# Squares of the differential queries and keys: ScalarE from PSUM in place of GpSimd from the SBUF copy

### What is the reference?

```python
dq = _rope_partial(_rms(dq.reshape(B, S, DIFF_HEADS, 2, DIFF_DK), diff_q_norm[l]), d_cos, d_sin)
dk = _rope_partial(_rms(dk.reshape(B, S, DIFF_HEADS, 2, DIFF_DK), diff_k_norm[l]), d_cos, d_sin)
do = _diff_attention(dq, dk, dv.reshape(B, S, DIFF_HEADS, DIFF_DV), lam)
...
def _rms(x, w=None):
    xf = x.astype(jnp.float32)
    y = xf * lax.rsqrt(jnp.mean(xf * xf, axis=-1, keepdims=True) + EPS)
```

### Which lines change?

ScalarE, right behind its copy of a piece, squares the same PSUM bank into `SQ`. GpSimd's squares go, and only its powers stay. TensorE's waits for a free bank are now on the square rather than the copy.

```diff
 # diff_pe, project_qk
             if h > 0:
-                pe.wait_ge(K.d_raw, p)
+                pe.wait_ge(K.d_sqr, p)
                 if p % 2 == 0:
                     pe.wait_ge(K.d_vc, p // 2)
             elif p >= 4:
-                pe.wait_ge(K.d_raw, p - 3)
+                pe.wait_ge(K.d_sqr, p - 3)
 # diff_pe, project_v
             if h > 0:
-                pe.wait_ge(K.d_raw, 2 * v + 2)
+                pe.wait_ge(K.d_sqr, 2 * v + 2)
 # diff_pe, ahead of scores(0)
-    pe.wait_ge(K.d_raw, 8)
+    pe.wait_ge(K.d_sqr, 8)
 # diff_act, copy_qk
         if p >= 2:
             act.wait_ge(K.d_nrm, p - 1)
         act.activation(K.RAW[p % 2], ps[6 if p >= 8 else p % 4], AF.Copy).then_inc(K.d_raw, 1)
+        if p >= 1:
+            act.wait_ge(K.d_red, p)
+        act.activation(K.SQ, ps[6 if p >= 8 else p % 4], AF.Square).then_inc(K.d_sqr, 1)
 # diff_pool
-    def square(p):
-        pool.wait_ge(*own)
-        pool.wait_ge(K.d_raw, p + 1)
-        if p >= 1:
-            pool.wait_ge(K.d_red, p)
-        pool.tensor_tensor(K.SQ, K.RAW[p % 2], K.RAW[p % 2], ALU.mult).then_inc(K.d_sqr, 1)
-        return K.d_sqr, p + 1
...
     for p in range(8):
-        own = square(p)
-        if p >= 1:
-            own = power(p - 1)
-    own = power(7)
+        own = power(p)
     for C in range(33):
         h, c = divmod(C, 4)
-        if C < 28:
-            own = square(2 * C + 8)
...
         if C < 28:
             own = power(2 * C + 8)
-            own = square(2 * C + 9)
         if C < 32:
             own = end_power(2 * C)
```

### What does the profiler show before the change?

One profiled execution on the slowest core, in us unless ns is written; L12 is line 12 of the kernel. 1 busy time (PEld: TensorE's weight loads), 2 busy tenths in 40 slices (PEclk: granted clock), 3 DMA queues, 4 the chain that ended last, 5 costly groups with the idle time before them and its releaser, 6 DMA issues.

```text
span 2712.8 us, 46464 instructions; the slowest of 8 cores (2696.2 to 2712.8 us)
## 1 busy us (share of the span) xinstructions
PE 2455.7 (91%) x15408; PEld 1247.3 (46%) x15408; DVE 1379.6 (51%) x2971; ACT 980.6 (36%) x1518; POOL 502.6 (19%) x681
## 2 busy tenths in 40 slices
PE   3999999979999997997888888888999999999996
PEld 1444444334444443445666666543443454444442
DVE  1444455556556553215777777633473353443346
ACT  3311111334444443112767666741372151111113
POOL 1100000010110111004555555411350020000002
PEclk9999999989999998998999999989999999999998
DMA  8333201240321203221000000014303552233003
GB/s 203 46 47 51 45 8 27 78 93 1 47 31 18 32 1 47 41 41 25 14 14 14 10 10 10 9 40 62 56 9 62 113 103 37 44 47 47 9 1 125
DMA packets 87206, 116.51 MB, mean 43 GB/s; under 512 B 2880, under 2 KB 77632, under 8 KB 86976
## 3 DMA queue, kind: packets, MB, share of 16 engines
q0 software_dynamic: 76272, 76.58, 18.9%
q1 hardware_dynamic: 10704, 36.95, 4.0%
HBM read 173.33 MB, written 16.78 MB: 70 GB/s over the span
## 4 chain that ended last, share of the span: by engine, by line
PE 78%; DVE 10%; issue 5%; DMA 4%; ACT 2%; POOL 2%; DVEq 0%; ACTq 0%; POOLq 0%; SPq 0%
PE ps L304 11%; PE ps L311 11%; PE ps L327 11%; PE ps L836 8%; PE ps L575 8%; PE ps L569 6%; PE ps L831 4%; PE ps L1277 3%; PE ps L659 2%; PE ps L1200 2%; PE ps L1252 2%; DMA sb_slot<-ffn_u 2%; PE ps L1828 2%; PE ps L1184 1%; DVE sb_X L1470 1%
## 5 line engine op out<-in xcount | busy, mean ns | idle before, releaser
L369 ACT ACTIVATE sb_arena<-ps 128x512 f32<-128x512 f32 x176 | 104.8, 596 | 761.1 <-PE ps L304 761.1
L400 DVE TENSOR_TENSOR sb_arena<-sb_arena,ps 128x512 bf16<-128x512 f32 x176 | 121.0, 688 | 488.1 <-PE ps L311 480.0
L1368 ACT ACTIVATE sb_X<-ps 128x1024 bf16<-128x1024 f32 (+1 forms) x288 | 274.7, 975 | 111.2 <-PE ps L1277 106.4
L836 PE MATMUL ps<-sb_slot,sb_HT 128*128 128x512 bf16 x1024 | 244.5, 383 | 14.6 <-ACT sb_arena L927 7.7
L311 PE MATMUL ps<-sb_HT,sb_slot 128*128 128x512 bf16 x896 | 216.0, 385 | 13.7 <-DMA sb_slot<-ffn_u 13.7
L327 PE MATMUL ps<-sb_slot,sb_arena 128*128 128x512 bf16 x960 | 217.0, 381 | 4.9 <-DVE sb_X L407 4.7
L407 DVE SCALAR_TENSOR_TENSOR sb_X<-ps,sb_X 128x512 f32<-128x512 f32 x288 | 193.4, 687 | 29.1 <-PE ps L327 22.9
L304 PE MATMUL ps<-sb_HT,sb_slot 128*128 128x512 bf16 x768 | 190.0, 392 | 11.7 <-DMA sb_slot<-ffn_g 6.8
L569 PE MATMUL ps<-sb_HT,sb_slot 128*128 128x512 bf16 x768 | 187.5, 388 | 11.9 <-DMA sb_slot<-app_w 7.5
L575 PE MATMUL ps<-sb_arena,sb_slot 128*128 128x512 bf16 x768 | 185.5, 385 | 0.0
L1277 PE MATMUL ps<-sb_X 128*128 128x130 bf16 x2176 | 180.0, 225 | 3.8 <-DVE sb_arena L1456 1.9
(11 more groups left out here) (233 smaller groups left out, 3834.4 us busy)
## 6 DMA issues: line engine op xcount, KB each, us to landing
xs<-sb_X SPq DMA_DIRECT2D x4, 2048.0 KB, 7.6
sb_slot<-app_w POOLq DMA_DIRECT2D x16, 512.0 KB, 5.4
y<-sb_X SPq DMA_DIRECT2D x16, 512.0 KB, 2.8
sb_slot<-ffn_d POOLq DMA_DIRECT2D x7, 1024.0 KB, 15.0
sb_slot<-ffn_u POOLq DMA_DIRECT2D x6, 1024.0 KB, 12.8
sb_X<-x SPq DMA_DIRECT2D x3, 2048.0 KB, 28.7
sb_slot<-app_r POOLq DMA_DIRECT2D x8, 768.0 KB, 8.2
sb_slot<-diff POOLq DMA_DIRECT2D x8, 768.0 KB, 7.3
```

Of the source, the lines that this page charges most:

```text
L400: dve.tensor_tensor(K.AT[b % 2][:, c, :], K.SG[cnt % 2], K.ps[2 + cnt % 2], ALU.mult).then_inc(K.f_mul, 1)
L836: ins = pe.matmul(ps[bank], K.HT[:, k, ts_], w[:, k, :], start=k == 0, stop=k == 7)
L1368: act.activation(K.PT[s_ % 3][:, :, 0:n], K.ps2[s_ % 2][:, :, 0:n], AF.Exp, scale=0.125).then_inc(K.d_exp, 1)
```

### What were the times without the change?

| what | value |
| --- | --- |
| time, median of 3 runs | 2724.2 us |
| the profiled execution's own time | 2714.37 us |
| its span on the slowest core | 2712.8 us |
| busy over the span: PE, DVE, ACT, POOL | 91%, 51%, 36%, 19% |
| prologue of the differential stage, 1230 to 1280 us: PE, DVE, ACT, POOL busy; granted clock | 34.05, 29.95, 11.22, 23.10 us; 0.80 |
| steady part, 1280 to 1750 us: PE, DVE, ACT, POOL busy; granted clock | 406.66, 338.00, 331.58, 240.29 us; 0.98 |
| copy of a piece from PSUM, L1338, ScalarE, x64 | 592 / 597 / 606 ns (min, median, max) |
| square of a piece, L1553, GpSimd, x64 | 1038 / 1147 / 1567 ns |
| reduction of a piece's squares, L1418, VectorE, steady part | 679 ns |
| table loads of ScalarE (L209, L369, L589, L1137, L1140, L1143, L1368, L1884) | 1283 ns each, 13 in all |

### What was expected?

The prediction took an engine loop to bound the prologue and TensorE the steady part. Up to 22 us less 7 us gave net 15 us, with the prologue's 9 us 24 us: 2701 us, range 2683 to 2724.

### What happened to the run time?

Faster: a run takes 1.1% less time than it did.

The changed kernel takes 2691.9 us (median of 4 runs, 2683.9 to 2696.5), the kernel before in the same series 2721.5 us (median of 4 runs). The ratio is 0.989, with a 95% interval of 0.985 to 0.992. That is 29.6 us less.

The account below looks back on a forecast made before the run.

Parts of the forecast that it names:

- Block end 0.8 us shorter: Steady part: VectorE's block end gets 0.8 us shorter; TensorE waits 1.3 us a group behind it, so 28 groups give up to 22 us.
- Seven microseconds taken off: Steady part: a group's second ScalarE square delays exponentials where there is little slack, costing 7 us and leaving net 15 us.
- a loop of 3.3 us in place of 4.82: Prologue: the previous piece's power runs beside the square, loop about 3.3 us; six steps at 1.5 us give 9 us.
- The way to the other side: ScalarE's in-order square waits for VectorE's reduction, delaying exponentials; at 1 us a group beyond the gain, about 2750 us; slower at 0.10.
- The sum: Whole kernel: net 15 us from the steady part, 24 us with the prologue, giving 2701 us.

### Why was the prediction right, and where its sizes were off?

The main cause of the result: while GpSimd squared a piece, VectorE's instructions with two SBUF inputs were held until GpSimd had finished, and that lengthened the block end (VectorE's work on the attention results of a finished block), behind which stands the scale for which TensorE waits. Taking the squares off GpSimd gave 19.5 us of the stage's 31.0 us in this way. Putting a GpSimd square back that nobody waits for gave the full steady length again (514.7 us against 515.1 us before and 495.6 us after). Putting a GpSimd power of 8 columns there, which is longer (1.87 us on average), left it at 495.5 us. The Trainium skill, "GPSIMD Engine Reference", section "Key points", says that GpSimd shares its SBUF interfaces with VectorE and contends with instructions that are in a 2-port performance mode or have two SBUF inputs. The traces agree for two inputs: a pair of such instructions took 1.40 us beside a square and 0.61 us otherwise, while a reduction with one input took 0.68 us either way.

The other 11.5 us came from the prologue by another mechanism: the power of one piece stood behind the square of the next in GpSimd's queue. The long power put in front of it made the prologue 48.1 us against 44.0 us before and 32.5 us after, although VectorE was not held. Holding had a part here too: per piece VectorE waited 0.94 us for the power, and a product took 1.06 us in place of 0.22 us beside the square, one after the other, against 1.74 us gained. With the queue order alone mended, a piece would by these rows have gained about 0.9 us, an estimate that no run tests.

Point by point:

- Block end 0.8 us shorter, in 28 groups up to 22 us: the mechanism held, and the size was close. The rows give 0.25 us on 56 instructions and 0.10 us on 56 others, 19.3 us, which is 0.69 us a group. The 0.8 us came from one group where the overlap was nearly full.
- Seven microseconds taken off for ScalarE's squares, which were to delay the exponentials: this is the term that was mis-sized most. The squares alone, added to the kernel before, changed the steady part from 515.1 to 514.6 us. The new waits for the PSUM bank (7.2 us) came ahead of a wait for VectorE's scale, which was 6.2 us shorter with them (31.0 against 37.2 us). What the squares cost with GpSimd's squares gone was not measured by itself.
- Prologue, a loop of 3.3 us in place of 4.82, 9 us in six steps: the loop measured 3.08 us. The square was summed into the loop, but it runs beside VectorE's rotated parts. Six steps at 1.74 us give 10.4 us of the 11.5.
- The way to the other side, ScalarE's in-order wait for the reduction: the wait exists, 20.9 us in 21 times, but with a second buffer for the squares it was gone and the steady part was 496.0 us against 495.6 us. It costs nothing.
- The sum: 24 us were forecast, 29.6 us measured (2701 against 2691.9 us). Set beside the 31.0 us by which the stage itself got shorter, it is short by the 7 us that were taken off and by 2.5 us in the prologue, and long by 2.5 us for the block end, so the errors cancel in small part.

### What carries over to other kernels?

Before moving work off GpSimd, look for the VectorE instructions whose duration varies with one shape, and sum up their excess. Here all of it in the steady part was 27.8 us, and the two shapes of the block end ahead of TensorE's wait made up 19.3 us, beside 19.5 us gained. The rest is not shown to be on the path. At the same time VectorE's waits for GpSimd's results (22.8 us for the squares) were worth nothing in that part: without them, but with GpSimd still streaming, it took 514.7 us against 515.1 us. An added instruction on an engine that is 71% busy can be free even where another engine waits for it, if that other engine has a longer wait right behind. The same queue order can be off the path in one part of a stage and set the pace in another, so price the parts one by one.

### What did the runs show of the hardware?

- VectorE instructions with two SBUF inputs are held rather than slowed: a product of 128x64 elements took 1.06 us in place of 0.22 us when it began 0.2 us into GpSimd's square of 1.16 us, and its end came 0.08 us behind the square's. A sum of 128x128 elements took 0.53 us in place of 0.28 us and ended 0.14 us behind, a pair of 128x128 took 1.40 us in place of 0.61 us and ended 0.15 us behind.
- Two inputs are not the whole rule. In the kernel before, a `TENSOR_SCALAR` of 128x2 elements, with one SBUF input, took 0.95 us in place of 0.15 us when it began 0.11 us into a square of 1.04 us. A reduction of 128x512 elements, also with one input, kept its 0.68 us in all 21 places where it began inside a square.
- It works the other way too. GpSimd's square took 1.57 us in place of 1.04 us, the shortest of 64, when it began with VectorE's two-input scale of 0.69 us, and its power of 8 columns 2.11 us in place of 1.64 us in the prologue of the changed kernel, where it began beside the same scale.
- GpSimd's power of 8 columns did not hold VectorE: inside one of 1.74 us the same pair took its usual 0.61 us.
- `Square` on ScalarE from PSUM took 0.59 us, as a copy does, and put between exponentials it brought no table load: one load of 1283 ns stands ahead of 288 exponentials and 56 such squares, as before. The Trainium skill, "ScalarE: Activation LUTs", section "Table sets: the hidden batching unit", says that cheap functions are in every set and names copy, relu, identity and abs. It does not name the square there; the trace shows it here for the square beside the exponential.
